# Mixed steps at every four dense matmuls, and the first FFN over seven groups before the GLA cores

## The diff under test

Places. Where the dense generators yielded after 8 matmuls of 512 columns (1.75 us) or 7 to 8 (1.6 us), they yield after four (0.87 or 0.8 us), and at one place `run` puts in at most one mixer step (`while` becomes `if`). The rates stay. The time after which norms and other delayed work are issued is counted in the same microseconds.

Order. FFN 0 runs over seven groups (1 to 6, then 0) back to back, with no mixer beside it; then GLA projections of group 0; then per group g the GLA core beside FFN 1 of group g-1 (for g = 0 beside FFN 0 of group 7), its output projection and the next GLA projections. FFN 2 of group 0 and FFN 1 of group 7 follow with no mixer, then the attention layer, where the output projection of group 4 follows FFN 2 of group 7 and no longer that of group 6. The background copies begin after the second FFN, with the GLA panels first. The set `again` is empty, so an odd panel of FFN 1 is no longer put back at the head of the background list. In the first prologue and after the attention output the norm's small operations run on VectorE and not on GpSimd, and after the GLA output the norms are issued 9 us later and not 4.4.

```diff
-    def rsqrt(dst, src, c0, n, inv_n, reads, t_dst):
+    def rsqrt(dst, src, c0, n, inv_n, reads, t_dst, eng=POOL):
...
-    again = set(range(P_FFN, 2 * P_FFN))
+    again = set()
...
-    def norm(b, s, h, n_idx):
-        norm_a(b, s)
+    def norm(b, s, h, n_idx, lag=4.4, eng=POOL):
+        norm_a(b, s, eng)
 
         def f():
             q = norm_h(b, s)
-            hb_open[q] = sched(1.8, ("h", h), lambda: norm_t(q, h, s, n_idx))
-        sched(4.4, ("h", h), f)
+            hb_open[q] = sched(1.8 if lag < 5 else 4.0, ("h", h), lambda: norm_t(q, h, s, n_idx))
+        sched(lag, ("h", h), f)
...
+    def prologue(b, g, src, h, n_idx, eng=POOL):
...
             for kc in range(KC):
                 mm(bank[bg], ring[i][:, kc, 0:128], hT[h][:, kc, :], kc == 0, kc == KC - 1,
                    [t_ring[i]] + t_hT[h], [t_bank[bg]], kc == KC - 1)
+                if kc == 3:
+                    yield 0.87
             act(sg[q][:], bank[bg], AF.Tanh, [t_bank[bg]], [t_sg[q], t_bank[bg]], scale=0.5)
             stt(sg[q][:], sg[q][:], 1.0, bank[bg], ALU.add, ALU.mult, [t_sg[q], t_bank[bg]], [t_sg[q], t_bank[bg]])
-            yield 1.75
+            yield 0.87
...
-                    if c in (7, 14):
-                        yield 1.6
+                    if c in (3, 7, 11, 15, 18):
+                        yield 0.8
...
-                yield 1.6
+                yield 0.8
...
                     mm(bank[d][:, 0:256], lhsT, ring[i0][:, kc, :], kc == 0, kc == KC - 1,
                        [t_ring[i0], tl], [t_bank[d]], False)
+                yield 0.87
...
-                           lambda s: G["t_vv"][s], b, g, hn, n_idx)
+                           lambda s: G["t_vv"][s], b, g, hn, n_idx, lag=9.0)
...
-                           lambda s: t_ao, b, g, hn, n_idx, store=store)
+                           lambda s: t_ao, b, g, hn, n_idx, store=store, eng=DVE)
...
             mstate["credit"] += mstate["rate"] * us
-            while mstate["credit"] >= 1.0:
+            if mstate["credit"] >= 1.0:
                 mstate["credit"] -= 1.0
...
-    pro = prologue(0, 0, "x", 0, 0)
+    pro = prologue(0, 1, "x", 0, 0, DVE)
...
+    ATT_OUT = {2: 0, 3: 1, 4: 2, 5: 3, 7: 4}
+    F0_ORDER = [1, 2, 3, 4, 5, 6, 0, 7]
+    plan += FIN[0] * 7 + GLA_ORDER
     for g in range(NG):
-        more = g + 1 < NG
-        plan += (FIN[0] if more else FIN[2]) + GO + (GLA_ORDER if more else DIFF_ORDER) + FIN[1]
+        plan += FIN[1 if g else 0] + GO + (GLA_ORDER if g + 1 < NG else [])
+    plan += FIN[2] + FIN[1] + DIFF_ORDER
     for g in range(1, NG):
         plan += FIN[2]
-        if 2 <= g <= 6:
+        if g in ATT_OUT:
             plan += DO
         plan += DIFF_ORDER
...
-    P, Q = 0, 1
-    bx = 0
-    run(ffn(0, 0, bx, P, Q, 1, store="xs"))
...
-    gla_alloc()
-    pro = prologue(1 - bx, 1, "x", P, 0)
-    run(glaproj(0, Q), side=pro, every=4.0)
-    bg += GO + FALL[1] + FALL[2] + DIFF_ORDER + DO + FALL[3]
-    bx = 1
+    b = 0
+    for n in range(7):
+        run(ffn(0, F0_ORDER[n], b, b, b if n == 6 else None, 1, store="xs"),
+            side=prologue(1 - b, F0_ORDER[n + 1], "x", 1 - b, 0))
+        if n == 0:
...
+            gla_alloc()
+        if n == 1:
+            bg += GLA_ORDER + GO + FALL[1] + FALL[2] + DIFF_ORDER + DO + FALL[3]
+        b = 1 - b
+    v, Q, P = b, 1 - b, b
+    run(glaproj(0, Q))
+
+    def chain(*gens):
+        for x in gens:
+            yield from x
+
+    for g in range(NG):
+        mixq.append((glacore(g), ("gla", g), None))
+        mstate["rate"], mstate["credit"] = 0.24, 1.0
+        nxt = (g + 1, 1) if g + 1 < NG else (0, 3)
+        side = chain(prologue(1 - v, nxt[0], "xs", Q, nxt[1]), loads(1 - v, g))
+        if g == 0:
+            run(ffn(0, F0_ORDER[7], v, P, store="xs"), side=side, every=6.5)
+        else:
+            run(ffn(1, g - 1, v, P, store="xs"), side=side, every=6.5)
+        mix_drain(("gla", g))
+        v = 1 - v
+        run(glaout(g, v, P, 2))
+        if g + 1 < NG:
+            run(glaproj(g + 1, Q))
 
     def queue_att(g):
         mixq.append((attention(g), ("att", g), lambda: g < 2 or ("out", g - 2) in done))
 
-    for g in range(NG):
-        more = g + 1 < NG
-        mixq.append((glacore(g), ("gla", g), None))
-        mstate["rate"], mstate["credit"] = 0.24, 1.0
-        ld = loads(1 - bx, g)
-        if more:
-            run(ffn(0, g + 1, bx, P, Q, 1, store="xs"), side=ld, every=24.0)
-        else:
-            run(ffn(2, 0, bx, P, Q, 4, store="xs"), side=ld, every=24.0)
-        mix_drain(("gla", g))
-        bo = 1 - bx
-        run(glaout(g, bo, P, 2))
-        if more:
-            run(glaproj(g + 1, Q))
-        else:
-            while bg or bg_wait:
-                bg_step()
-            k.dma(SP, t_gf, None, [(gf[:], gfin_d)])
-            att_alloc()
-            run(dproj(0, Q))
-            queue_att(0)
-            mstate["rate"], mstate["credit"] = 0.66, 0.0
-        if g + 2 < NG:
-            side = prologue(1 - bo, g + 2, "x", Q, 0)
-        else:
-            side = prologue(1 - bo, g + 2 - NG, "xs", Q, 3)
-        run(ffn(1, g, bo, P, store="xs"), side=side)
-        P, Q = Q, P
+    run(ffn(2, 0, 1 - v, Q, Q, 4, store="xs"), side=loads(1 - v, 0))
+    run(ffn(1, 7, v, P, store="xs"))
+    while bg or bg_wait:
+        bg_step()
+    k.dma(SP, t_gf, None, [(gf[:], gfin_d)])
+    att_alloc()
+    run(dproj(0, Q), side=prologue(1 - v, 1, "xs", P, 3), every=4.0)
+    queue_att(0)
+    mstate["rate"], mstate["credit"] = 0.66, 0.0
+    bx = 1 - v
 
 
     def do_attout(g, side=None, every=1.2, hn=None, n_idx=None, store=True):
...
 
     cur = {"b": bx}
     for g in range(1, NG):
-        out = g - 2 if 2 <= g <= 6 else None
+        out = ATT_OUT.get(g)
         run(ffn(2, g, cur["b"], P, Q, 4, store="xs"),
             side=None if out is None else loads(1 - cur["b"], out), every=20.0)
         if out is not None:
```

More of the change, by code:

```diff
@@ L339, in build_nc @@
     t_rq = [[k.tile(f"rq{i}_{c}") for c in range(3)] for i in range(12)]
-    def rsqrt(dst, src, c0, n, inv_n, reads, t_dst):
+    def rsqrt(dst, src, c0, n, inv_n, reads, t_dst, eng=POOL):
         x, y, t = [rq[:, i, c0:c0 + n] for i in range(3)]
         tx, ty, tn = t_rq[c0 if n == 1 else 8 + (c0 - 8) // 4]
-        ts(x, src, inv_n, EPS, ALU.mult, ALU.add, reads, [tx], eng=POOL)
-        ts(y.bitcast(I32), x.bitcast(I32), -0.5, float(0x5F3759DF), ALU.mult, ALU.add, [tx], [ty], eng=POOL)
-        ts(x, x, -0.5, None, ALU.mult, None, [tx], [tx], eng=POOL)
+        ts(x, src, inv_n, EPS, ALU.mult, ALU.add, reads, [tx], eng=eng)
+        ts(y.bitcast(I32), x.bitcast(I32), -0.5, float(0x5F3759DF), ALU.mult, ALU.add, [tx], [ty], eng=eng)
+        ts(x, x, -0.5, None, ALU.mult, None, [tx], [tx], eng=eng)
         for it in range(2):
@@ L350, in rsqrt @@
             if n == 1:
-                ts(t, y, y, x, ALU.mult, ALU.mult, [ty, tx], [tn], eng=POOL)
-                ts(o, t, 1.5, y, ALU.add, ALU.mult, [tn, ty], [to], eng=POOL)
-            else:
[L354 to L357, removed]
+                ts(t, y, y, x, ALU.mult, ALU.mult, [ty, tx], [tn], eng=eng)
+                ts(o, t, 1.5, y, ALU.add, ALU.mult, [tn, ty], [to], eng=eng)
+            else:
+                tt(t, y, y, ALU.mult, [ty], [tn], eng=eng)
+                tt(t, t, x, ALU.mult, [tn, tx], [tn], eng=eng)
+                ts(t, t, 1.5, None, ALU.add, None, [tn], [tn], eng=eng)
+                tt(o, t, y, ALU.mult, [tn, ty], [to], eng=eng)
     conv_tok = {}
@@ L467, in flush, with norm_a @@
             e[2]()
-    def norm_a(b, s):
+    def norm_a(b, s, eng=POOL):
         i = b * NS + s
         act(junk[:], xt[b][:, s, :], AF.Square, [t_xt[b][s]], [t_junk, t_ssq[i]], accum_out=ssq[:, i:i + 1])
-        rsqrt(rstd[:, i:i + 1], ssq[:, i:i + 1], i, 1, 1.0 / D, [t_ssq[i]], t_rstd[i])
+        rsqrt(rstd[:, i:i + 1], ssq[:, i:i + 1], i, 1, 1.0 / D, [t_ssq[i]], t_rstd[i], eng)
     hb_open = [None, None]
@@ L526, in store_out @@
         out_toks.append(tok)
-    def prologue(b, g, src, h, n_idx):
+    def prologue(b, g, src, h, n_idx, eng=POOL):
         for s in range(NS):
@@ L533, in prologue @@
         for s in range(NS):
-            norm(b, s, h, n_idx)
+            norm(b, s, h, n_idx, eng=eng)
             yield
@@ L635, in featproj, with outproj @@
                 cons(c0 + 2 * pi + cc, d)
-                yield 1.75
-    def outproj(pids, src, t_src, b, g, hn=None, n_idx=None, store=False):
+                yield 0.87
+    def outproj(pids, src, t_src, b, g, hn=None, n_idx=None, store=False, lag=4.4, eng=POOL):
         def cons(pp, s, d):
@@ L645, in cons @@
                 if hn is not None:
-                    norm(b, s, hn, n_idx)
+                    norm(b, s, hn, n_idx, lag, eng)
         yield from tokproj(pids, src, t_src, cons)
@@ L1104, in att_out_after @@
         return g == 0 and 5 or g == 3 and 6 or g == 6 and 7 or None
-    plan += FIN[0] + GLA_ORDER
```

(27 more changed lines are left out.)

## The program it belongs to

```python
def swiglu_ffn(h, w_in, w_down):
    gate, up = jnp.split(h @ w_in, 2, axis=-1)
    return (jax.nn.silu(gate) * up) @ w_down
...
    for i in range(DEPTH):
        g, w_in, w_down = ffn_pre[i]
        x = x + 0.5 * swiglu_ffn(rms_norm(x, g), w_in, w_down)
        x = x + mixers[i](rms_norm(x, mix_norms[i]))
        g, w_in, w_down = ffn_post[i]
        x = x + 0.5 * swiglu_ffn(rms_norm(x, g), w_in, w_down)
    return rms_norm(x, final_norm)
```

## The kernel as it stood

| | |
|---|---|
| median of 3 runs | 6438.08 us |
| lowest, highest | 6345.11, 6901.95 us |
| the profiled execution: time, span of its slowest core | 6343.43 us, 6342.4 us |
| spans of its 8 cores | 6312.8 to 6342.4 us |
| granted clock of its cores | 0.978 to 0.980 |

### Profiler output for the unedited kernel

How to read it: one execution, slowest core, us unless ns; L and a number is a source line. 1 busy time by engine, 2 the same in 40 slices (tenths; PEclk the granted TensorE clock), 3 DMA queues, 4 the chain that set the end, 5 groups by cost and what they waited for, 6 DMA issues and landing times.

```text
span 6342.4 us, 105100 instructions; the slowest of 8 cores (6312.8 to 6342.4 us)
## 1 busy us (share of the span) xinstructions
PE 5811.9 (92%) x36763; PEld 3036.6 (48%) x37344; DVE 2174.4 (34%) x3458; ACT 2197.7 (35%) x3602; POOL 1163.0 (18%) x3276
## 2 busy tenths in 40 slices
PE   6877999999999999999999899998999999999998
PEld 2443454545454545454454545454554444444444
DVE  2432444444444444434333222222223222222223
ACT  1221121212222212222334445454554455445441
POOL 1121111111111111122131312121111211111111
PEclk9998999999999999999999999999999999999999
DMA  9689878787878454464546455453545434443343
GB/s 182 168 210 211 248 211 245 208 249 203 255 207 253 156 176 160 170 188 155 175 140 210 128 164 161 139 188 111 181 126 179 148 130 140 157 159 129 120 143 130
DMA packets 392001, 1111.77 MB, mean 175 GB/s; under 512 B 41775, under 2 KB 148672, under 8 KB 391488
## 3 DMA queue, kind: packets, MB, share of 16 engines
q1 hardware_dynamic: 361776, 1000.69, 47.5%
q0 software_dynamic: 28704, 103.87, 10.2%
q10 hardware_dynamic: 1008, 0.46, 0.0%
HBM read 1015.64 MB, written 193.07 MB: 191 GB/s over the span
## 4 chain that ended last, share of the span: by engine, by line
PE 71%; DMA 12%; ACT 5%; issue 5%; POOL 3%; DVE 3%; SPq 0%; POOLq 0%; ACTq 0%; DVEq 0%
PE ps_all L306 70%; DMA sb_gf<-wpan 4%; ACT sb_work L310 4%; DMA wbf<-sb_gf 2%; DMA sb_ring<-wpan 2%; POOL sb_rq L323 1%; DMA wbf<-sb_ring 1%; PE ps_all L492 1%; DMA sb_ring<-wbf 1%; ACT sb_junk L310 1%; DVE sb_xt L327 1%; DVE sb_hT L316 1%; DMA sb_wdn<-wpan 1%; POOL sb_work L316 1%; DVE sb_work L331 1%
## 5 line engine op out<-in xcount | busy, mean ns | idle before, releaser
L306 PE MATMUL ps_all<-sb_hT,sb_ring 128*128 128x512 bf16 x12395 | 2905.9, 385 | 162.7 <-DMA sb_ring<-wpan 83.1
L306 PEld LDWEIGHTS ps_all<-sb_hT,sb_ring 128*128 128x128 bf16 x12800 | 1232.0, 99 | 1530.6 <-issue 253.8
L310 ACT ACTIVATE sb_work<-ps_all 128x1024 bf16<-128x1024 f32 (+1 forms) x1248 | 1152.2, 923 | 908.7 <-PE ps_all L306 905.0
L306 PE MATMUL ps_all<-sb_wdn,sb_work 128*128 128x512 bf16 x5456 | 1262.1, 381 | 29.9 <-DMA sb_wdn<-wpan 11.3
L306 PE MATMUL ps_all<-sb_work 128*128 128x129 bf16 (+5 forms) x11136 | 1099.0, 254 | 179.9 <-ACT sb_work L310 154.9
L310 ACT ACTIVATE sb_sg<-ps_all 128x512 f32<-128x512 f32 x768 | 457.8, 597 | 2188.2 <-PE ps_all L306 2160.2
L327 DVE SCALAR_TENSOR_TENSOR sb_sg<-sb_sg,ps_all 128x512 f32<-128x512 f32 x768 | 528.1, 688 | 1645.0 <-ACT sb_sg L310 1643.1
L306 PEld LDWEIGHTS ps_all<-sb_work 128*128 128x128 bf16 (+1 forms) x11136 | 634.4, 97 | 853.7 <-issue 823.1
L306 PEld LDWEIGHTS ps_all<-sb_wdn,sb_work 128*128 128x128 bf16 x5632 | 539.7, 98 | 610.9 <-issue 33.4
L316 DVE TENSOR_TENSOR sb_work<-ps_all,sb_sg 128x512 bf16<-128x512 f32 x704 | 486.2, 691 | 515.2 <-PE ps_all L306 510.8
L310 ACT ACTIVATE sb_junk<-sb_xt 128x1024 bf16<-128x1024 f32 x224 | 236.3, 1055 | 602.8 <-DVE sb_xt L327 482.4
(11 more groups left out here) (70 smaller groups left out, 2432.2 us busy)
## 6 DMA issues: line engine op xcount, KB each, us to landing
sb_ring<-wbf SPq DMA_DIRECT2D x893, 512.0 KB, 4.4
sb_wdn<-wbf SPq DMA_DIRECT2D x329, 512.0 KB, 5.6
xs<-sb_xt SPq DMA_DIRECT2D x124, 512.0 KB, 3.1
sb_xt<-xs SPq DMA_DIRECT2D x124, 512.0 KB, 5.9
sb_gf<-wpan POOLq DMA_DIRECT2D x108, 512.0 KB, 8.9
wbf<-sb_gf SPq DMA_DIRECT2D x108, 512.0 KB, 4.9
sb_work<-vcache SPq DMA_DIRECT2D x288, 130.0 KB, 4.3
sb_work<-kcache SPq DMA_DIRECT2D x288, 128.0 KB, 3.8
```

What stands on the lines that cost most here:

```text
L306: k.op(PE, lambda: nc.tensor.matmul(out, lhsT=lhsT, rhs=rhs, start=start, stop=stop, skip_group_check=skip), reads=reads, writes=writes, i ...
L310: k.op(ACT, lambda: nc.scalar.activation(out=out, in_=in_, func=func, **kw), reads=reads, writes=writes)
```

## A guess before measuring

TensorE was taken to bound the kernel nearly everywhere. 6342 less 85 (start) and 120 (attention), norms 0, gave 6137 us; with 25 us kept back, 6162. Predicted: 6165 us, range 6080 to 6290.

## Timing with the edit

New time over old: 0.9714, so faster.

| | us |
|---|---|
| undisturbed runs before (beside this comparison) | 6345.1, 6354.4 |
| undisturbed runs of the changed kernel | 6156.1, 6173.4, 6174.1 |
| ratio of the two | 0.9714 (95% interval 0.9672 to 0.9755) |
| profiled execution: time; its cores 0 to 3 | 6308.6; 6124.0 to 6150.4 |

The kernel is 2.9% faster, about 180 us. In every kernel here some executions have one die at a lower granted clock and take longer, and the changed kernel's profiled execution is one of them (its cores 4 to 7, at clock 0.95). For small differences I also use what I call the middle cores: the median of each die's four spans, and of these the median over the dies that were not disturbed.

What follows compares the result with a forecast made beforehand.

Steps and rivals of the forecast that it cites:

- 120 of 156 us: Attention layer: with one step at a place and four dense matmuls between, 120 of 155.9 us of exp waits go.
- the start: From 100 to 700 us: 50 us of idle, some 15 for GLA and 20 for the clock, 85 us won back.
- The first pass of FFN 1: Stretch from 500 to 700 us: panels copied during FFN 0 win back 50 us idle and 20 us of clock.
- The cold GLA projections: Start: GLA panels copied while FFN 0 goes over its groups, worth some 15 us.
- The waits of the norms: TensorE's waits on scaled rows, 91.4 us in 40: later issue helps, earlier transposes may add waits; counted at 0.
- the slower case: Earlier transposes make norms wait, copies starve the ring, exp meets tanh: 6400 us; chance of slower 0.04.
- 25 us were held back: Reserve of 25 us for denser DMA load beside FFN 0 and attention steps left over after the last groups.
- the 530: Whole kernel: idle TensorE time of 530 us in the 6342 us span, which the change could win back.

## Review

### Why the prediction was right

I forecast 6165 us; the undisturbed runs took 6156.1 to 6174.1 us, where the kernel before took 6345.1 and 6354.4.

The main cause of the gain, and the larger part, is that two attention steps no longer adjoin. The prediction said so: a credit of 1.16 at a place lets two steps follow each other now and then, the second waits for the exp of the first, and one step at a place with four dense matmuls between covers the exp of 923 ns. It counted 120 of 156 us. The exp waits fell from 154.5 to 30.1 us; with the finer places alone the kernel ended 104 us earlier, 103 us of it behind the 18th FFN pass, where nearly all of the attention lies, and with the steps put in pairs it ended 446 us later than the changed kernel, with 445 us of exp waits at the same 0.79 us each. In the changed kernel, too, that part became 109 us shorter. The right step was to divide the waits by their number (155.9 us in 198) and to find in the code which pairs they were.

The second part, the start, was counted at 85 us: with the background copies begun beside FFN 0, the panels of GLA and FFN 1 would come as bf16. It measured 82 us with the new order alone, and 79 us is what the changed kernel gained up to the end of the 18th FFN pass. That the sum fits so well is partly luck, because its terms were not all right:

- The first pass of FFN 1 was to be 50 us of idle time and 20 us of clock. It took 61 us over the next such pass, and in the new order it takes 181.5 us with its panels copied ahead and 233.4 us without: 52 us. The busy time of the same matmuls fell by 25 us in this part of the kernel. This term holds.
- The cold GLA projections were to give 15 us. They give about 4: left cold in the changed kernel, their stage takes 195.3 us and not 191.0 (means of four cores).
- Not seen was the second pass of FFN 0. Before, the background copies began just ahead of it, while half of its panels still came as f32, and with the GLA projections of its group it cost 67 us over warm stages. In the new order one copy begins beside it and not eight, and it costs 25 us over the next (147.0 against 121.6). Copies put beside it again made it 22 us longer; taken from beside it before, they made that stage 14 to 28 us shorter.
- Not counted by itself was the price of the copies beside the dense passes of FFN 0, 4 to 8 us for each of five, 31 us in all. It is not a net loss: before, the stages with FFN 1 took 191.7 to 194.8 us while copies ran and 185.6 once they had ended, some 28 us in four stages. What can be said on core 1 is this: the cold stages became 103 us cheaper (61 for FFN 1, and 67 less 25), and the kernel was 81 us ahead at the end of the 18th pass, so the warm stages together became some 22 us dearer. A part of it is the finer places, which cost 12 us in this stretch (with the old places the changed kernel is that much faster there, mean of cores 0 to 3); how the rest divides is open.

The waits of the norms were counted at no change. They grew by 9 us in all, from 91.8 to 101.2, and in the attention layer by 15 us (from 52.1 to 66.9). With the finer places alone there were 51 such waits and not 40, so earlier transposes did meet rows that were not ready, as the slower case had it, but they came to 95.0 us; with the new order alone it was 100.3 us. The slower case also had the copies starve the ring; waits on the ring's bf16 loads grew by 13 us, from 30.2 to 43.4.

25 us were held back for a denser DMA load beside FFN 0 and for attention steps left over at the end of the last groups. The first did come, with the 31 us above; of the second no run shows a price. The two gains did not get in each other's way: 82 and 104 us, each measured alone, make 186 us, and together they gave 191 us. By the slowest core, which the metric takes, the gain is some 180 us, and the forecast sum, 205 us less the 25, came out at 180. The forecast also took TensorE to be idle for 530 us; 581 matmuls are missing from that core's trace, and on core 1, which has them all, it is 489 us. No term was worked out from the 530.

### What to carry to other kernels

When a program places small chained steps between dense work at build time, what counts is that no two steps adjoin, more than how many there are on average: divide the wait by its count, compare with the step that feeds it, and make the places finer until one step per place pays the rate. Background copies are best started when the foreground has stopped reading cold data, and ahead of the first cold pass they are to spare; what they save there (here 52 us) has to be set against what they slow on the way (here some 30 us). Look, too, at what stands behind a copy's store in the order of the engine that issues it: here the loads of the dense work did. Time stages by a marker instruction that each of them ends with; windows of fixed times mix stages as soon as the order changes.

### What the runs showed of the hardware

The granted clock follows the waits on DMA. Where TensorE waited for cold panels, the windows show 0.86 to 0.93, and as soon as the panels came in time it was 1.00; in the second pass of FFN 0 it was 0.93, and 0.86 with copies beside it. The engine's levels are 1.2 and 2.4 GHz, so by an estimate from the mean a window at 0.86 has 28% of its time at the lower one. So cold waits cost more than they last: of the 194 us that core 1 gained, 35 us are busy time of the same matmuls, 25 of them in the part with the cold panels. The Trainium skill ("TensorE: Matmul & The Clock Gate", section "HAM oscillation — how this bites in real kernels") describes the same, bursts of matmuls between waits for DMA that run at the lower clock; the trace agrees. Not every wait for a DMA did this here: in 560 us of FFN 0 with 18 waits on bf16 loads, 20 us in all and 3.5 us the longest, the mean clock was 1.00.

I had not expected that the twelve panels of the GLA projections could come as f32 for almost nothing. They did: their stage, with a pass of FFN 0 and a GLA core, took 195.3 us, and 191.0 us with the panels copied ahead (means of four cores). This is a net price: the late copies left the first 47 us of that stage without copies beside it.
